# The memory's high keys from a second Silu pass on ScalarE, and the residual in halves, weighed out of PSUM

## The edit

The high part of the memory's keys is written by a second Silu activation on ScalarE, from the same convolution output, ahead of the one in place; VectorE's cast is gone, and GpSimd's low part waits for both. In the tail ScalarE keeps only the Square of an output job. VectorE multiplies the job by the post-norm's weights out of PSUM into `res` and so frees the bank; the residual is then one pass (times the row's factor, plus x), made and signalled in halves of 512 columns. The post-norm's weights and x are loaded in slot `T_TAIL + 7`, on semaphores of their own, rather than after `y_made`. The split of the last output weight tile on ScalarE comes after the first output job's Square rather than before it, and VectorE's splits are put among its eight weighing passes.

```diff
-            "out": "act", "gate": "dve"}
+            "out": "dve", "gate": "dve"}
...
+            if t == T_TAIL + 7:
+                sp.wait_ge(S["av_done"], SB_UNITS)
+                sp.dma_start(post_bc[:], post_norm_w.broadcast_to([P, D_MODEL])).then_inc(S["post_loaded"], 16)
+                sp.dma_start(x_res[:], x_own_rows[0:OWN, :].rearrange("(t p) d -> p t d", p=P)).then_inc(S["tail_loaded"], 16)
...
         sp.wait_ge(S["y_made"], 2)
         load_gate_raw(0)
-        sp.dma_start(x_res[:], x_own_rows[0:OWN, :].rearrange("(t p) d -> p t d", p=P)).then_inc(S["tail_loaded"], 16)
-        sp.dma_start(post_bc[:], post_norm_w.broadcast_to([P, D_MODEL])).then_inc(S["tail_loaded"], 16)
...
         def turn_residual(t):
-            pe.wait_ge(S["h_done"], t + 1)
             for half in range(2):
+                pe.wait_ge(S["h_done"], 2 * t + half + 1)
                 turn(res, t, half).then_inc(S["h_turned"], 1)
...
                                      accum_out=post_ss[:, t, n:n + 1]).then_inc(S["post_sq"], 1)
-                nc.scalar.copy(res[:, t, n * WC:(n + 1) * WC], o[:, 0:WC]).then_inc(S["freed_act"], 1)
...
         def conv_silu(ci, h):
             act.wait_ge(S["conv_tapped"], ci + 1)
+            if ci >= ML_HEADS:
+                g = ci // ML_HEADS - 1
+                until(act, S["ml_scored"], 4 * (g - 1))
+                nc.scalar.activation(kml[g % 2][:, h, 0, :], conv_out[:, h, :], ACT.Silu).then_inc(S["k_hi_done"], 1)
             nc.scalar.activation(conv_out[:, h, :], conv_out[:, h, :], ACT.Silu).then_inc(S["silu_done"], 1)
...
-        for n in range(W_TAIL + 1, W_GATE):
+        for n in range(W_TAIL + 1, W_GATE - 1):
             w_high(n)
         for j, k0, k1 in JOB_SLOTS[T_END]:
             n, t = JOBS[j]["n"], JOBS[j]["t"]
             evacuate(j)
+            if (t, n) == (0, 0):
+                w_high(W_GATE - 1)
...
-        def keys_high(g, h):
-            dve.wait_ge(S["silu_done"], 4 + 4 * g + h + 1)
-            until(dve, S["ml_scored"], 4 * (g - 1))
-            nc.vector.tensor_copy(kml[g % 2][:, h, 0, :], conv_out[:, h, :]).then_inc(S["k_hi_done"], 1)
...
+        def weigh_out(i):
+
+            j = JOB_SLOTS[T_END][i][0]
+            n, t = JOBS[j]["n"], JOBS[j]["t"]
+            cols = slice(n * WC, (n + 1) * WC)
+            dve.wait_ge(S["job_done"], j + 1)
+            dve.wait_ge(S["post_sq"], 4 * t + n + 1)
+            nc.vector.tensor_tensor(res[:, t, cols], job_bank(j)[:, 0:WC], post_bc[:, cols], ALU.mult).then_inc(S["freed_dve"], 1)
...
-            step(nc.vector.scalar_tensor_tensor(out=res[:, t, :], in0=res[:, t, :], scalar=post_rstd[:, t, 1:2], in1=post_bc[:],
-                                                op0=ALU.mult, op1=ALU.mult))
-            nc.vector.tensor_tensor(res[:, t, :], res[:, t, :], x_res[:, t, :], ALU.add).then_inc(S["h_done"], 1)
+            for half in range(2):
+                cols = slice(half * 512, (half + 1) * 512)
+                nc.vector.scalar_tensor_tensor(out=res[:, t, cols], in0=res[:, t, cols], scalar=post_rstd[:, t, 1:2], in1=x_res[:, t, cols],
+                                               op0=ALU.mult, op1=ALU.add).then_inc(S["h_done"], 1)
...
-        for n in range(W_TAIL, W_GATE + 1):
-            w_low_dve(n)
-        dve.wait_ge(S["tail_loaded"], 32)
+        w_low_dve(W_OUT + 1)
+        w_low_dve(W_OUT + 2)
+        dve.wait_ge(S["post_loaded"], 16)
+        weigh_out(0)
+        w_low_dve(W_OUT + 3)
+        weigh_out(1)
+        w_low_dve(W_GATE)
+        weigh_out(2)
+        weigh_out(3)
+        dve.wait_ge(S["tail_loaded"], 16)
         residual(0)
+        weigh_out(4)
+        w_low_dve(W_GATE + 1)
+        weigh_out(5)
         for half in range(2):
             turned_low(S["ht_hi"], half + 1, S["ht_lo"], 0, half)
-        w_low_dve(W_GATE + 1)
         w_low_dve(W_GATE + 2)
+        weigh_out(6)
+        weigh_out(7)
...
         def keys_low(g, h):
             pool.wait_ge(S["k_hi_done"], 4 * g + h + 1)
+            pool.wait_ge(S["silu_done"], 4 + 4 * g + h + 1)
```

More of the change, by code:

```diff
@@ L569, in build_program @@
     decay_of = lambda n: unit_cols(decay, decay4, n)
-    names = """ident_loaded bias_if_loaded const_loaded vec_loaded rows_loaded0 rows_loaded1 rows_loaded2 rows_loaded3 rows_loaded4 stage_loaded own_loaded0 own_loaded1 gates_loaded gate_raw_loaded0 gate_raw_loaded1 gate_raw_loaded2 gate_raw_loaded3 norm_loaded tail_loaded bias_loaded p_loaded out_stored
+    names = """ident_loaded bias_if_loaded const_loaded vec_loaded rows_loaded0 rows_loaded1 rows_loaded2 rows_loaded3 rows_loaded4 stage_loaded own_loaded0 own_loaded1 gates_loaded gate_raw_loaded0 gate_raw_loaded1 gate_raw_loaded2 gate_raw_loaded3 norm_loaded post_loaded tail_loaded bias_loaded p_loaded out_stored
         consts_ready pool_ready squares_done mean_ready rstd_done stat_done stat_read
@@ L1841, in _ @@
                 queries_low(t - T_ML - 4)
-            g, i = divmod(t - T_ML - 6, 8)
-            if 0 <= g < GROUPS and i < 4:
-                keys_high(g, i)
             for j in EVAC_AT.get(t - 1, []):
@@ L1947, in _ @@
             turned_low(S["ht_hi"], half + 3, S["ht_lo"], 1, half)
-        dve.wait_ge(S["h_done"], 2)
+        dve.wait_ge(S["h_done"], 4)
         embed(0)
```

## What the kernel has to compute

```python
def reference(x, p, pre_norm_w, w_in, ..., w_out, post_norm_w, ple_w_up, ple_w_gate, ple_b_gate):
    h = x
    for i in range(DEPTH):                                   # DEPTH = 1
        u = _rmsnorm(h, pre_norm_w[i])
        proj = u @ w_in[i]
        sb_q, sb_k, sb_v, sb_z, ml_q, ml_k, ml_v, ml_o, ml_z, ml_i, ml_f = _split_cols(proj)
        ...
        qk = jax.nn.silu(_causal_conv(jnp.concatenate([ml_q, ml_k], axis=-1), ml_conv_w[i], ml_conv_b[i]))
        ml_q, ml_k = jnp.split(qk, 2, axis=-1)
        y_ml = _mlstm_chunkwise(... ml_q ... ml_k ...)       # 4 heads x 128
        ...
        y = jnp.concatenate([y_sb, y_ml], axis=-1) @ w_out[i]
        h = h + _rmsnorm(y, post_norm_w[i])

        gate = jax.nn.sigmoid(h @ ple_w_gate[i] + ple_b_gate[i])
        h = h + gate * (p[i] @ ple_w_up[i])
    return h
```

## Baseline

| what | value |
| --- | --- |
| time before, median of 3 runs | 697.07 us (695.59 to 705.17) |
| the profiled execution's own time | 703.99 us |
| its span, slowest core (core 1); all cores | 702.5 us; 689.0 to 702.5 us |
| TensorE matmul busy | 660.6 us (94%) |
| VectorE busy | 521.9 us (74%) |
| ScalarE busy | 390.4 us (56%) |
| GpSimd busy | 97.2 us (14%) |
| mean granted clock, cores 0 and 1 / cores 2 to 7 | 0.951, 0.944 / 0.984 to 0.990 |
| share of the chain that ended last: TensorE, VectorE, ScalarE, DMA | 70%, 12%, 5%, 5% |
| a 512 KB weight tile half, issue to landing (median) | 7.2 us |

### One profiled run, no edit

How to read it: one execution, slowest core, us unless ns; L and a number is a source line. 1 busy time by engine, 2 the same in 40 slices (tenths; PEclk the granted TensorE clock), 3 DMA queues, 4 the chain that set the end, 5 groups by cost and what they waited for, 6 DMA issues and landing times.

```text
span 702.5 us, 16218 instructions; the slowest of 8 cores (689.0 to 702.5 us)
## 1 busy us (share of the span) xinstructions
PE 660.6 (94%) x4835; PEld 630.9 (90%) x4835; DVE 521.9 (74%) x1437; ACT 390.4 (56%) x839; POOL 97.2 (14%) x124
## 2 busy tenths in 40 slices
PE   3978799999999999988999999999999999999897
PEld 3878799999999999987889999999999999997897
DVE  3587988788878888789779888776665557678284
ACT  4578553535353555356367767666454456686551
POOL 1400010101010120101000011110100000033350
PEclk9997688888889999999999999999999999999899
DMA  8998475151516143556030303030305026546901
GB/s 231 297 272 273 131 191 189 38 194 43 190 51 206 47 171 121 146 155 181 1 121 1 121 1 121 1 122 1 122 1 181 1 59 213 148 120 198 293 39 61
DMA packets 21189, 88.74 MB, mean 126 GB/s; under 512 B 3376, under 2 KB 5808, under 8 KB 15344
## 3 DMA queue, kind: packets, MB, share of 16 engines
q1 hardware_dynamic: 21104, 87.70, 40.5%
HBM read 68.82 MB, written 17.83 MB: 123 GB/s over the span
## 4 chain that ended last, share of the span: by engine, by line
PE 70%; DVE 12%; issue 7%; ACT 5%; DMA 5%; DVEq 1%; SPq 1%; ACTq 0%; POOL 0%; POOLq 0%
PE proj L845 52%; PE bank L910 4%; PE bank L892 3%; DVE w_lo L623 2%; DMA stage_g<-x_groups 2%; PE bank L986 2%; PE bank L963 2%; PE bank L928 2%; DMA stage<-x_own_t 2%; ACT w_hi L1116 1%; DVE conv_out L1534 1%; PE bank L936 1%; DMA w_in<-w_tiles 1%; DVE w_lo L619 1%; PE bank L952 1%
## 5 line engine op out<-in xcount | busy, mean ns | idle before, releaser
L845 PE MATMUL proj<-w_hi,u_lo 128*128 128x256 f32 (+2 forms) x592 | 194.5, 329 | 3.9 <-ACT res L1169 3.2
L845 PE MATMUL proj<-w_hi,u_hi 128*128 128x256 f32 (+2 forms) x592 | 187.4, 317 | 0.0
L845 PE MATMUL proj<-w_lo,u_hi 128*128 128x256 f32 (+2 forms) x592 | 187.2, 316 | 0.0
L845 PE MATMUL proj<-u_hi,w_lo 128*128 128x256 f32 x512 | 152.9, 299 | 3.5 <-DVE vml L1489 2.0
L845 PE MATMUL proj<-u_lo,w_hi 128*128 128x256 f32 x512 | 149.1, 291 | 0.0
L845 PE MATMUL proj<-u_hi,w_hi 128*128 128x256 f32 x512 | 149.0, 291 | 0.0
L845 PEld LDWEIGHTS proj<-w_hi,u_lo 128*128 128x128 f32 x592 | 119.3, 202 | 9.4 <-issue 4.4
L845 PEld LDWEIGHTS proj<-w_hi,u_hi 128*128 128x128 f32 x592 | 119.0, 201 | 5.6
L845 PEld LDWEIGHTS proj<-w_lo,u_hi 128*128 128x128 f32 x592 | 119.2, 201 | 4.6
L845 PEld LDWEIGHTS proj<-u_hi,w_lo 128*128 128x128 f32 x512 | 103.7, 202 | 4.2 <-issue 4.1
L845 PEld LDWEIGHTS proj<-u_lo,w_hi 128*128 128x128 f32 x512 | 103.5, 202 | 0.1
(11 more groups left out here) (217 smaller groups left out, 1368.8 us busy)
## 6 DMA issues: line engine op xcount, KB each, us to landing
w_in<-w_tiles SPq DMA_DIRECT2D x46, 512.0 KB, 7.2
stage_g<-x_groups SPq DMA_DIRECT2D x8, 1024.0 KB, 7.1
x_in<-x_rows SPq DMA_DIRECT2D x16, 512.0 KB, 7.8
u_kept<-u_hi SPq DMA_DIRECT2D x8, 1024.0 KB, 9.6
u_kept<-u_lo SPq DMA_DIRECT2D x8, 1024.0 KB, 12.0
u_hi<-u_kept SPq DMA_DIRECT2D x8, 1024.0 KB, 7.1
u_lo<-u_kept SPq DMA_DIRECT2D x8, 1024.0 KB, 9.8
gate_raw<-w_tiles SPq DMA_DIRECT2D x4, 1024.0 KB, 18.6
```

The costliest lines, as they stand in the source:

```text
L845: mm = pe.matmul(o, stationary(a, k), moving(b, k), start=(k == 0 and i == 0), stop=(k == depth - 1 and i == 2))
```

## On the chip

Run time went down by 1.1%.

The kernel after takes 0.9888 of the time before, 95% interval 0.9839 to 0.9937: against 697.07 us that is 689.3 us (685.9 to 692.7), 7.8 us less. In some executions of every kernel here a pair of cores ran at a mean granted clock of about 0.95 and set the time, so beside the ratio, which averages these in unequal numbers, stands the median of the executions in which every core kept 0.975 or more (called undisturbed here), and spans of single cores are compared at that clock. That median is 692.24 us after (5 executions), and 694.8 to 696.5 us for the kernel before on the two chips of the experiments. The ratio rests on 16 executions before and seven after. Nine of the 16 lie at 703.8 to 705.7 us, as the profiled one does; the other seven, at 695.6 to 698.4 us, have a median of 696.83 us (the clocks of their cores are not on record), and five of the seven after are the undisturbed ones.

What follows compares the result with a forecast made beforehand. TensorE was taken to bound both places changed; 3.2 + 2.6 + 0.9 = 6.7 us off 697.07 gave 690.4, and half a microsecond given back led to 691 us, range 686.5 to 697.5.

Steps and rivals of the forecast that it cites:

- the first stop: Tail, after the second output job: TensorE stands 3.2 us as both projection banks wait for ScalarE's copies; the change removes it.
- the stretch at 0.50 behind it: Tail, after the 3.2 us stop: TensorE runs at half the granted clock; expected to go with the stop.
- 3.2 us of idle time: Tail, TensorE's stop after the second output job: removed by the change, 3.2 us gained.
- 2.6 us of lost clock: Tail, three 2 us stretches behind the stop: 23 matmuls short, at 9 a microsecond 2.6 us, expected back.
- 0.9 us of residual wait: Tail, last transposes: their 0.9 us wait ends with the second residual in halves and one pass less.
- The half microsecond that I gave back: Tail: eight VectorE passes out of PSUM, in order with weight splits, may hold a bank; half a microsecond given back.
- I count nothing for: Memory stage: 9.0 us off VectorE and 13.3 us onto ScalarE, neither ending a long TensorE wait; counted as no gain.
- The other side that I feared: Memory stage: Silu passes precede value-bank evacuations, all 13.3 us reach TensorE; 704 us with the tail's gain.

## Looking back

### Why the prediction was right, and which step missed

I forecast 691 us with a range of 686.5 to 697.5; measured were 0.9888 of 697.07, or 689.3 us, and like with like 692.2 us against 696.8. So the 6.1 us that I forecast stand against 4.6 us.

**The main cause.** The time came mostly out of the tail: TensorE stood still in one of two places there and then ran for some microseconds at half the granted clock, and the change removes both places. With everything but the second Silu pass on the keys the kernel took 692.4 us against 696.5, and the tail from the transposes of y to the end fell from 63.2 to 64.8 us to 58.9 to 59.9. One place is the third output job, held up to 3.6 us because both projection banks in PSUM waited for ScalarE, which itself waited for the last output weight tile. The other is the last transposes, held 2.1 to 2.3 us by the whole-row residual on cores 0, 2, 5 and 6.

**Neither half does it alone.** With the split of the last output weight tile moved behind the first output job, and nothing else, the kernel took 697.8 us (two executions) against 696.5: the first stop shrank to 1.7 us or less, and residual waits of 2.2 to 4.5 us came. Taking the move back out of the changed kernel gave 695.3 us, against 692.4 on the same chip for the kernel with the move and without the second Silu pass: no residual wait, but a first stop of up to 4.2 us on the cores whose weight tile landed last, and the slowest core is the time. Which of the weighing out of PSUM, the halves and the earlier loads ended the residual's wait was not separated.

**Point by point.** That the first stop and the stretch at 0.50 behind it go together was right: with 27 matmuls in the stop the clock stayed at 1.00, and after the change 19 matmuls stand in 2 us where 9 to 11 stood. The Trainium skill, "TensorE: Matmul & The Clock Gate", Part 1, describes a gate with two states, 1.2 and 2.4 GHz, that follows how busy TensorE has been. The traces agree in the two levels: behind the 3.2 us stop before the change, and behind one of 4.2 us with the split's move taken back, the granted clock was 0.50, and ahead of it 1.00; values between the two stand only in stretches of 2 us that hold a step, and where the stop was filled the clock did not fall there.

The sum was 3.2 us of idle time, 2.6 us of lost clock and 0.9 us of residual wait, 6.7 us. It was read from core 1, whose tail went from 64.7 to 59.4 us, 5.3 us: the 6.7 less the 1.4 us that TensorE now waits for VectorE's weighing passes. The half microsecond that I gave back for those was the mis-sized term. The larger part of the 1.4 us, 1.1 us, is the bank of the first job: VectorE first splits its halves of two weight tiles, and then reads the job out. These four splits took 4.7 us while GpSimd split weights too, where the next two, with GpSimd idle, took 1.3 us.

That core 1 could stand for all cores was luck. On cores 0, 2, 5 and 6 the stops in the output jobs were 0.7 to 2.1 us and the clock fell behind the residual, for which TensorE waited 2.2 to 2.9 us and not 0.9; only the tails came out alike, 63.2 to 64.8 us on all cores.

The step that failed is "I count nothing for" the memory stage. The new pass on ScalarE in place of the cast on VectorE took 1.2 us out of it: 244.8 to 245.5 us from the first key score to the next stage's first score with the cast on VectorE, 243.5 to 244.1 with the second Silu, in each of the kernels run. I had reasoned that TensorE had no long wait there for either pass. It had short ones on VectorE, and with 281 ns less for VectorE to do for each of the keys some went, but not all. On two cores whose clock stayed at 1.00 through the stretch, core 4 before and core 1 with the second Silu pass alone, TensorE was idle in it for 11.1 and 10.4 us: the waits for VectorE's pieces of the scores (tile `pml`) fell from 3.7 to 2.4 us, while one for its gate sums (`a_col`) grew from 1.7 to 3.0 us. What made up the rest was not isolated.

So an underestimate (1.2 us in the memory stage) stood against an overestimate (0.9 us in core 1's tail, 6.2 us forecast and 5.3 measured), and that the two partly cancel is luck as well. The other side that I feared, 13.3 us of Silu passes on ScalarE reaching TensorE, did not show: the passes ran and the stretch became shorter.

**Why the residual no longer waits.** VectorE's part from the sum of squares to the finished residual of the second tile. Before, core 6 (start us, duration, engine, line, operation, tiles):

```profile
663.30 0.14 DVE L1907 TENSOR_REDUCE post_rstd<-post_ss 128x1 f32<-128x4 f32 x1
664.59 2.23 DVE L1911 SCALAR_TENSOR_TENSOR res<-res,post_rstd,post_bc 128x1024 f32<-128x1024 f32 x1 [1.14 <-POOL post_rstd L2053]
666.92 2.10 DVE L1913 TENSOR_TENSOR res<-res,x_res 128x1024 f32<-128x1024 f32 x1
```

After, core 1:

```profile
661.33 0.15 DVE L1915 TENSOR_REDUCE post_rstd<-post_ss 128x1 f32<-128x4 f32 x1
662.60 3.40 DVE L1921 SCALAR_TENSOR_TENSOR res<-res,post_rstd,x_res 128x512 f32<-128x512 f32 x2 [1.12 <-POOL post_rstd L2074]
```

From the sum to the end it was 5.7 us (663.30 to 669.02) and is 4.7 (661.33 to 666.00), and the first transposes need only its first half. The weights' pass still exists, but before the row's factor is known, in eight pieces of 0.42 us while jobs run.

### What to carry to other kernels

Two stops in a row on one engine hide each other: the time lost at the first covers the wait for the second, and removing one alone can win little or nothing (here 695.3 and 697.8 us against 696.5, with both gone 692.4). Read the waits on every core, not on the slowest one only, and list what becomes the next stop before pricing the first. Where an engine both reads out PSUM and waits for loads in one program order, put the read-out ahead of the wait. To give it to another engine was not enough here: VectorE's read-out still waited for ScalarE's Square behind the load, and the stop stayed at up to 4.2 us until the Square went ahead too.

### What the runs showed of the hardware that was not expected

The same pass with two SBUF inputs cost VectorE more while GpSimd worked. In the kernel before, core 4, the first tile's two residual passes took 1.28 and 1.23 us with GpSimd idle, the second tile's 2.22 and 2.13 us while GpSimd split a weight tile. After, on core 1, two halves took 1.42 us for the first tile and 3.40 us for the second. The weighing passes, which read PSUM and one tile of SBUF, took 0.41 to 0.43 us each, whether GpSimd worked or not. The Trainium skill, "SBUF — State Buffer", Who interferes with whom, says that a VectorE instruction with two SBUF inputs contends with a GpSimd instruction that reads SBUF, and that one with at most one SBUF input, outside the two-port modes, does not; both agree with these rows. This also bears on the memory stage, where taps (529 to 492 ns) and GpSimd's low parts (857 to 750 ns) became shorter when the cast left VectorE, though no run here tells which pair of instructions collided.

A wait of the same length did not always cost the clock. In the kernel before with only the split moved, core 1 stood for the residual two times, 4.5 us in total and 2.2 at the longest; the clock stayed at 1.00 behind the first stop and fell to 0.50 behind the second, and on cores 2 and 6 it stayed at 1.00 behind stops of 2.2 us.
